# Last down projection of a two-layer encoder trunk: Strassen's seven products in two passes

## The chip, the cores and the metric

The kernel runs on one core of one Trainium2 chip. The metric is the device time of one execution in microseconds. The engines are PE (TensorE, matmul; its weight loads are shown as PEld), DVE (VectorE), ACT (ScalarE), POOL (GpSimd) and SP (SyncE, which here only issues DMAs). SBUF is the memory that all engines read; PE writes to the eight banks of PSUM.

## The reference, cut to what matters

512 positions of 1024 channels go through two layers, each a token mixer and a gated feed-forward (FFN), and a last RMS norm:

```
def conv_glu_ffn(xn, w_up, conv_w, conv_b, w_down):     # w_up 1024 x 5632, w_down 2816 x 1024
    h = xn @ w_up
    hc = conv_b + sum(hp[:, j:j + s] * conv_w[j] for j in range(3))   # hp: h padded by two positions
    gate, up = jnp.split(hc, 2, axis=-1)
    return (jax.nn.silu(gate) * up) @ w_down
...
    h = h + conv_glu_ffn(rmsnorm(h, norm2_g[l]), w_up[l], conv_w[l], conv_b[l], w_down[l])
return rmsnorm(h, final_g)
```

All of it is float32. The change touches the second layer's FFN, from the activation to the last norm.

## The kernel before, in words

**Split matmuls.** A float32 product is made of three matmuls of operands that are rounded for PE: high x high, high x low, low x high. ACT rounds a block to its high part (a copy to another type), DVE subtracts this from the block and gets the low part. Weights come by DMA into `raw` (four slots of 1024 columns); ACT writes `whi` (L1009), DVE writes `wlo` (L1362), two slots each. All engines work through lists of their own, with semaphores between them: `w_lo` counts low parts, `used` counts units whose matmuls are done.

**The FFN.** The 2816 hidden channels are 22 chunks of 128. A unit of the up projection is 24 matmuls of 512 positions (8 input chunks x 3, L655 to L657) into one of the four `dense` banks, and two units (gate and up) make a pair, one chunk of activations. For each pair DVE evacuates both banks (L1643), ACT and DVE do the three conv taps and the gate (L1192, L1649, L1652, L1660, L1664), ACT rounds the activations (L1213) and DVE subtracts (L1671). In each layer this is done in two halves: up projection of 12 chunks, down projection of these, then 10 chunks. A down unit has weights on the stationary side and positions as columns, and its result is added to `h`.

**The last half.** In the second half of the last layer (`down_last`) positions are on partitions: the activations are the stationary side, the weights the moving one (L925 to L927), in ten units of two chunks x 512 output channels: five for the left 512 channels, five for the right. Each unit has 4 tiles (128 positions each) x 2 chunks x 3 = 24 matmuls; the last tile of the last unit is made in two halves of 256 columns (L937 to L939). The residual `h` is turned by PE (L911, 32 transposes) and copied by ACT (L1231) into `y_sum`. DVE adds the banks (L1727, L1847, L1854), and squares, root and reciprocal of the norm follow tile by tile. POOL multiplies the left halves by the gain (L1887); otherwise it only adds squares (L1870). SP loads a down unit when the low part of the unit four back is there.

The split on ACT and on DVE:

```
fn(whi[:, s, 0:cols], raw[:, r, 0:cols], ACT.Copy).then_inc(w_hi.sem, 1)
ve.tensor_tensor(wlo[:, s, 0:cols], raw[:, r, 0:cols], whi[:, s, 0:cols].bitcast(F32), ALU.subtract)
```

## Time and profile before

| what | value |
|---|---|
| median of three executions | 1467.76 us (1467.6 to 1468.1) |
| span of the profiled execution | 1465.1 us |
| time of the profiled execution itself | not listed apart from the three above |
| PE busy | 1456.5 us (99%) |
| DVE, ACT, POOL busy | 964.0, 671.7, 45.8 us |
| HBM read | 136.52 MB, 95 GB/s over the span |

The span runs from the first to the last instruction of the profiled execution. A matmul's recorded duration (390 ns) overlaps that of the next, since matmuls are pipelined; the distance of two starts is what one takes of PE. A row of a timeline has the start, the duration, the engine, the line, and in brackets the idle time ahead with what ended it.

### The profile page before, as it was taken

The numbers are of one execution on the slowest core, as the hardware profiler recorded it, in microseconds if no ns is written. First come the engines' busy times: TensorE is split into PE (matmuls) and PEld (weight loads), VectorE is DVE, ScalarE is ACT, GpSimd is POOL, SyncE is SP. The second block draws the span as 40 slices with busy tenths as digits, with TensorE's granted clock in tenths as the row PEclk, the third lists the DMA queues.
The fourth block names the chain that finished last, engine by engine and source line by source line (L and its number), as shares of the span: only waits on it lengthen the run. The fifth ranks groups of instructions, "written<-read, shape, count | busy, mean of one in ns | idle before, by whom it ended". The sixth has DMA issues, their size and how long they took to land.

```text
span 1465.1 us, 19634 instructions
## 1 busy us (share of the span) xinstructions
PE 1456.5 (99%) x7055; PEld 1205.3 (82%) x7055; DVE 964.0 (66%) x1625; ACT 671.7 (46%) x1153; POOL 45.8 (3%) x34
## 2 busy tenths in 40 slices
PE   9999999999999999999999999999999999999998
PEld 7888888888888888888888888888888888888886
DVE  7877667655787734776477776665658776357753
ACT  8655555443544422343474555544344443234434
POOL 0000000002100000000200000000030000000001
PEclk9999999999999999999999999999999999999999
DMA  6322222232333233322432222222323322332331
GB/s 249 92 68 92 82 59 86 73 104 83 116 100 100 75 98 115 97 86 79 129 128 87 78 82 66 73 87 76 117 89 101 97 90 82 105 111 90 100 106 67
DMA packets 43673, 139.67 MB, mean 95 GB/s; under 512 B 5824, under 2 KB 5952, under 8 KB 43344
## 3 DMA queue, kind: packets, MB, share of 16 engines
q1 hardware_dynamic: 43024, 137.73, 29.8%
q8 instruction: 46, 0.75, 0.2%
q10 hardware_dynamic: 576, 0.97, 0.2%
q14 instruction: 27, 0.22, 0.0%
HBM read 136.52 MB, written 2.10 MB: 95 GB/s over the span
## 4 chain that ended last, share of the span: by engine, by line
PE 96%; DVE 2%; ACT 1%; issue 0%; DMA 0%; DVEq 0%; ACTq 0%
PE dense L655 28%; PE dense L656 28%; PE dense L657 28%; PE turned L738 2%; PE branch L765 1%; PE dense L925 1%; PE dense L927 1%; PE dense L926 1%; PE dense L670 1%; PE dense L672 1%; PE dense L671 1%; PE scores L730 1%; PE scores L727 1%; PE branch L751 1%; ACT tmp L1163 0%
## 5 line engine op out<-in xcount | busy, mean ns | idle before, releaser
L655 PE MATMUL dense<-hg,whi 128*128 128x512 f32 x1304 | 515.7, 395 | 0.2
L657 PE MATMUL dense<-hg,wlo 128*128 128x512 f32 x1304 | 508.3, 390 | 0.0
L656 PE MATMUL dense<-hg,whi 128*128 128x512 f32 x1304 | 507.9, 390 | 0.0
L1009 ACT ACTIVATE whi<-raw 128x1024 fp32r<-128x1024 f32 (+3 forms) x268 | 264.3, 986 | 435.1 <-PE dense L657 408.5
L1362 DVE TENSOR_TENSOR wlo<-raw,whi 128x1024 fp32r<-128x1024 f32 (+3 forms) x268 | 304.7, 1137 | 194.7 <-ACT whi L1009 192.9
L655 PEld LDWEIGHTS dense<-hg,whi 128*128 128x128 f32 x1304 | 245.4, 188 | 52.1 <-DVE wlo L1362 2.6
L657 PEld LDWEIGHTS dense<-hg,wlo 128*128 128x128 f32 x1304 | 244.8, 188 | 52.1
L656 PEld LDWEIGHTS dense<-hg,whi 128*128 128x128 f32 x1304 | 245.1, 188 | 48.2 <-issue 0.2
L655 PE MATMUL dense<-act,whi 128*128 128x512 f32 x528 | 207.2, 392 | 0.0
L657 PE MATMUL dense<-act,wlo 128*128 128x512 f32 x528 | 205.6, 389 | 0.0
L656 PE MATMUL dense<-act,whi 128*128 128x512 f32 x528 | 205.5, 389 | 0.0
L655 PEld LDWEIGHTS dense<-act,whi 128*128 128x128 f32 x528 | 99.1, 188 | 21.4 <-DVE wlo L1362 0.7
L657 PEld LDWEIGHTS dense<-act,wlo 128*128 128x128 f32 x528 | 99.1, 188 | 20.8
L656 PEld LDWEIGHTS dense<-act,whi 128*128 128x128 f32 x528 | 99.2, 188 | 19.8
L1213 ACT ACTIVATE act<-v 128x512 f32 (+1 forms) x44 | 27.8, 633 | 127.6 <-DVE v L1664 127.6
L1643 DVE TENSOR_TENSOR q<-dense,rt 128x512 f32<-128x512 f32 x88 | 60.8, 691 | 38.6 <-PE dense L657 38.6
L1192 ACT ACTIVATE k<-q,conv 128x512 f32<-128x512 f32 x88 | 70.5, 801 | 14.8 <-DVE q L1643 14.8
L1652 DVE SCALAR_TENSOR_TENSOR k<-q,conv,k 128x512 f32<-128x512 f32 x88 | 66.1, 752 | 11.3 <-DVE k L1649 4.7
L1606 DVE TENSOR_TENSOR tmp<-dense,rt 128x512 f32<-128x512 f32 x48 | 33.1, 689 | 57.2 <-PE dense L657 57.0
L1649 DVE SCALAR_TENSOR_TENSOR k<-q,conv,k 128x512 f32<-128x512 f32 x88 | 65.6, 745 | 2.2 <-ACT k L1192 1.8
L1135 ACT ACTIVATE probT<-turned 128x128 f32<-128x128 f32 (+3 forms) x64 | 27.9, 436 | 53.8 <-PE turned L738 53.5
L1122 ACT ACTIVATE prob<-prob,nmx 128x128 f32<-128x128 f32 (+3 forms) x64 | 36.0, 562 | 26.2 <-DVE nmx L1511 25.8
(221 smaller groups left out, 1361.0 us busy)
## 6 DMA issues: line engine op xcount, KB each, us to landing
raw<-in_w_up SPq DMA_DIRECT2D x88, 512.0 KB, 3.5
raw<-in_w_gate SPq DMA_DIRECT2D x48, 512.0 KB, 3.5
raw<-in_w_in SPq DMA_DIRECT2D x26, 512.0 KB, 3.5
raw<-in_w_down SPq DMA_DIRECT2D x32, 384.0 KB, 3.0
raw<-in_w_out SPq DMA_DIRECT2D x16, 512.0 KB, 3.5
raw<-in_w_down SPq DMA_DIRECT2D x16, 320.0 KB, 2.9
raw<-in_w_down_last SPq DMA_DIRECT2D x10, 512.0 KB, 3.5
raw<-in_w_v SPq DMA_DIRECT2D x8, 512.0 KB, 3.5
```

The source lines that it names most:

```text
L655: mm(out, a, xhi, start=start, stop=False)
L656: mm(out, a, xlo, start=False, stop=False)
L657: return mm(out, b, xhi, start=False, stop=stop)
L738: last = nc.tensor.transpose(bank_t[:, j * P:(j + 1) * P], prob[i % NPROB][:, j * P:(j + 1) * P], ident[:, :])
L1009: fn(whi[:, s, 0:cols], raw[:, r, 0:cols], ACT.Copy).then_inc(w_hi.sem, 1)
L1122: fn(prob[i % NPROB][:, 0:w], prob[i % NPROB][:, 0:w], ACT.Exp, bias=nmx[:, r:r + 1], accum_out=sums[:, r:r + 1]).then_inc(s_exp.sem, 1)
L1192: fn(cv[i][jj], hpad[i][jj][:, 2:HP], ACT.Identity, scale=cpar(l, i * FF + pair, 2), bias=cpar(l, i * FF + pair, 3)).then_inc(tap2.sem, 1)
L1362: ve.tensor_tensor(wlo[:, s, 0:cols], raw[:, r, 0:cols], whi[:, s, 0:cols].bitcast(F32), ALU.subtract).then_inc(w_lo.sem, 1)
L1606: ve.tensor_tensor(tmp[u[2] % 2][:, :], b[:, :], rt[:, :], ALU.mult).then_inc(gate_x.sem, 1)
L1643: ve.tensor_tensor(hpad[i][jj][:, 2:HP], bank[2 * jj + i][:, :], rt[:, :], ALU.mult).then_inc(hp.sem, 1)
L1649: ve.scalar_tensor_tensor(out=cv[i][jj], in0=hpad[i][jj][:, 1:HP - 1], scalar=cpar(l, i * FF + pair, 1), in1=cv[i][jj], op0=ALU.mult, op1= ...
L1652: ve.scalar_tensor_tensor(out=cv[i][jj], in0=hpad[i][jj][:, 0:S], scalar=cpar(l, i * FF + pair, 0), in1=cv[i][jj], op0=ALU.mult, op1=ALU.a ...
```

## The change

**The scheme.** In the last layer the FFN isn't halved any more: all 22 chunks are projected up in one go, then all are projected down with positions on partitions. The positions are taken in two halves of 256, the hidden chunks in 11 pairs (even and odd chunk), the output channels in two halves of 512, so every pair is a product of 2 x 2 blocks. Strassen's scheme makes it with seven products of sums of blocks where eight were needed. Seven sums over all pairs, with two tiles each, don't fit into eight banks, so there are two passes over the weights: `p1`, `p5`, `p6`, `p4` in the first, then `p7`, `p2`, `p3`. Each product is 2 tiles x 3 matmuls of 512 columns.

**Sums of operands.** POOL makes the sums of weight blocks, in place in the raw weights: three per pair in the first pass (L2058, L2061, L2063), one in the second (L2070). It also makes those of activation blocks: two of 256 columns per pair (L2051, L2053) during the up projection (the last pair's behind the third pair's weights), and one of 512 per pair in the second pass (L2073). The raw activations stay in SBUF; DVE's subtraction and ACT's rounding of activations leave the up projection. Both are done on the sums instead, in `last_hi` (ACT) and `last_lo` (DVE, L1841): per pair five pieces of 1024, 512, 256, 1024 and 256 columns in the first pass, four of 512, 512, 1024 and 256 in the second.

**Buffers.** Operands have two sets: set 0 in `whi`, `wlo` and `probT`, set 1 in `hg`, the input of the up projection. Raw weights have three: two in `raw`, one in `hg`. A piece of pair q is rounded once PE is through with a product of pair q - 2. The weights of a pair are 1 MB or 768 KB, each in two transfers, issued by SP when the low part of the pair three back is there.

**Folds.** DVE adds the products to each other and to `y_sum`: four folds behind the splits of the second pass's first pair, then two per pair for five pairs, the rest at the end. The residual is turned and copied during the first up units. At the end the last two pairs are taken together, tile by tile, so that the norm of the first tiles runs beside the last matmuls.

```diff
-LAST_GROUPS = HALVES[1] // 2
-LAST_UNITS = 2 * LAST_GROUPS
+KP = FF // 2
+FIRST_PASS, SECOND_PASS = ("p1", "p5", "p6", "p4"), ("p7", "p2", "p3")
+FIRST_ENDS = ("p1", "p6", "p5", "p4")
...
+LAST_W = {"p1": 0, "p5": S, "p6": 2 * S, "p4": 3 * S, "p2": 0, "p3": S, "p7": 2 * S}
+LAST_X = {"p1": 0, "p6": H2, "p5": 2 * H2, "p4": 3 * H2, "p3": 0, "p7": H2, "p2": 2 * H2}
+SPLITS_1 = ("w01", "x01", "x2", "w23", "x3")
+SPLITS_2 = ("w2", "x01", "w01", "x2")
+NEEDS = {"p1": "x01", "p5": "x2", "p6": "w23", "p4": "x3", "p7": "x01", "p2": "x2", "p3": "x2"}
...
+FOLDS = [("u", 0), ("u", 1), ("v", 0), ("v", 1)]
+LATE_FOLDS = [("w", 0), ("w", 1), ("u21", 0), ("u21", 1), ("v12", 0), ("v12", 1), ("v22", 0), ("v22", 1), ("p4", 0), ("p4", 1)]
...
+        w_ops = [[whi[:, :, :].rearrange("p s n -> p (s n)"), wlo[:, :, :].rearrange("p s n -> p (s n)")],
+                 [hg_flat[:, 0:4 * S], hg_flat[:, 4 * S:8 * S]]]
+        x_ops = [[probT_r[:, 0:2 * S], probT_r[:, 2 * S:4 * S]], [hg_flat[:, 8 * S:10 * S], hg_flat[:, 10 * S:12 * S]]]
+        raw_last = [raw_flat[:, 0:4 * S], raw_flat[:, 4 * S:8 * S], hg_f[:, 12 * S:16 * S]]
...
             def load_down_last(l):
-                for u in range(LAST_UNITS):
-                    f = DOWN0[1] + u
-                    s = f % RAW
-                    sp.wait_ge(w_lo.sem, w_lo.at(l, NMIX + f - RAW))
-                    sp.dma_start(raw[:, s, :], A["w_down_last"][u]).then_inc(raw_in[s], 16)
-                    if u == RAW:
-                        sp.wait_ge(used.sem, used.at(l, NMIX + DOWN0[1] - 1))
+                for q_ in range(2 * KP):
+                    if q_ < 2:
+                        sp.wait_ge(w_lo.sem, w_lo.at(l, NMIX + NUP - 3 + 2 * q_))
+                    elif q_ == 2:
+                        sp.wait_ge(used.sem, used.at(l, NMIX + NUP - 1))
+                    else:
+                        sp.wait_ge(last_l, split_at(q_ - 3, "w23" if q_ - 3 < KP else "w01"))
+                    src = A["w_last1"][q_] if q_ < KP else A["w_last2"][q_ - KP]
+                    end = 4 * S if q_ < KP else 3 * S
+                    sp.dma_start(raw_last[q_ % 3][:, 0:2 * S], src[:, 0:2 * S]).then_inc(last_in[q_ % 3], 16)
+                    sp.dma_start(raw_last[q_ % 3][:, 2 * S:end], src[:, 2 * S:end]).then_inc(rest_in[q_ % 3], 16)
+                    if q_ == KP:
...
+            def tile(q_, x, t, start, stop, to=None, cols=slice(0, S)):
+                at = LAST_W[x]
+                a, b = [w_ops[q_ % 2][i][:, at + cols.start:at + cols.stop] for i in range(2)]
+                at = LAST_X[x] + t * P
+                x_hi, x_lo = [x_ops[q_ % 2][i][:, at:at + P] for i in range(2)]
+                to = bank_of[x][t][:, cols] if to is None else to
+                mm(to, x_hi, a, start=start, stop=False)
+                mm(to, x_hi, b, start=False, stop=False)
+                return mm(to, x_lo, a, start=False, stop=stop)
...
             def down_last(l):
...
-                for u in range(LAST_GROUPS):
-                    pe.wait_ge(w_lo.sem, w_lo.at(l, NMIX + DOWN0[1] + u))
-                    for t in range(T):
-                        if u == 0:
-                            pe.wait_ge(hp.sem, hp.at(l, 2 * FF - NBANK + t))
-                        last = tile(0, u, t, u == LAST_GROUPS - 1)
-                        if u == LAST_GROUPS - 1 and t < T - 1:
-                            last.then_inc(fin_mm, 1)
-                    last.then_inc(used.sem, 1)
-                    if u == 1:
-                        pe.wait_ge(h_mid.sem, h_mid.at(l, C - 1))
-                        for t in range(T):
-                            turn_residual(t, 0)
...
+                for q_ in range(2 * KP - 2):
+                    for x in order_of(q_):
+                        pe.wait_ge(last_l, split_at(q_, NEEDS[x]))
+                        if q_ == 0 and x == "p1":
+                            pe.wait_ge(fin_res, 2 * T)
+                        if q_ == 0 and x in ("p6", "p4"):
+                            pe.wait_ge(hp.sem, hp.at(l, NUP - 3 if x == "p6" else NUP - 1))
+                        for t in range(2):
+                            if q_ == KP and x == "p7":
+                                pe.wait_ge(copied, t + 1)
+                            elif q_ == KP:
+                                pe.wait_ge(fold, FOLD_AT[("v" if x == "p2" else "u", t)])
+                            last = tile(q_, x, t, q_ in (0, KP), q_ == KP - 1)
+                            if q_ == KP - 1 and t == 0:
+                                last.then_inc(tile_a, 1)
+                        last.then_inc(last_p, 1)
+                ends = (2 * KP - 2, 2 * KP - 1)
+                for x in SECOND_PASS[0:2]:
+                    for t in range(2):
+                        for q_ in ends:
+                            pe.wait_ge(last_l, split_at(q_, NEEDS[x]))
+                            last = tile(q_, x, t, False, q_ == ends[1])
+                        last.then_inc(tile_b, 1)
+                for q_ in ends:
+                    last = tile(q_, "p3", 0, False, q_ == ends[1])
+                last.then_inc(tile_b, 1)
+                tile(ends[0], "p3", 1, False, False)
+                tile(ends[1], "p3", 1, False, True, cols=slice(0, 2 * P)).then_inc(tile_b, 1)
+                pe.wait_ge(fold, FOLD_AT[("p4", 1)])
+                tile(ends[1], "p3", 1, True, True, to=bank[2][:, 0:2 * P], cols=slice(2 * P, S)).then_inc(tile_b, 1)
...
+                        if l == L - 1:
+                            pe.wait_ge(rms.sem, rms.at(l, 1))
+                            for t in range(T):
+                                turn_residual(t, j)
...
+            def last_hi(l, q_, what):
+                first = q_ < KP
+                s, r = q_ % 2, raw_last[q_ % 3]
+                if q_ >= 2:
+                    x = {"w01": "p5", "x01": "p6", "x2": "p5", "w23": "p4", "x3": "p4"}[what] if q_ < KP else order_of(q_ - 2)[-1]
+                    act.wait_ge(last_p, product_at(q_ - 2, x))
+                elif what[0] == "w":
+                    act.wait_ge(used.sem, used.at(l, NMIX + NUP - (2 if (q_, what) == (0, "w01") else 1)))
+                elif q_ == 1:
+                    act.wait_ge(used.sem, used.at(l, NMIX + NUP - 1))
+                if what[0] == "w":
+                    act.wait_ge(last_in[q_ % 3], 16 * (q_ // 3 + 1))
+                    act.wait_ge(w_sums, 3 * q_ + (1 if what == "w01" else 3) if first else 3 * KP + q_ - KP + 1)
+                elif first and what != "x3":
+                    act.wait_ge(pair_sum, 2 * q_ + 2)
+                elif first:
+                    act.wait_ge(glu.sem, glu.at(l, 2 * q_ + 1))
+                elif what == "x01":
+                    act.wait_ge(x_sums, q_ - KP + 1)
+                fn(last_to(q_, what, 0), last_from(q_, what), ACT.Copy).then_inc(last_h, 1)
...
+                conv_tap2(l, 0, 1, last)
+                for q_ in range(2 * KP):
+                    for what in splits_of(q_):
+                        last_hi(l, q_, what)
+                        if (q_, what) == (0, "w23"):
+                            gated(l, 0, last, 1)
...
+                to = x_raw[:, dsl(pair, 1), :].rearrange("p c s -> p (c s)") if l == L - 1 else th[jj]
...
+            def last_lo(q_, what):
+                dve.wait_ge(last_h, split_at(q_, what))
+                ve.tensor_tensor(last_to(q_, what, 1), last_from(q_, what), last_to(q_, what, 0).bitcast(F32),
+                                 ALU.subtract).then_inc(last_l, 1)
...
+                if x == "u":
+                    dve.wait_ge(copied, t + 1)
+                    ve.tensor_tensor(u_sum[t], w_sum[t], bank_of["p6"][t][:, :], ALU.add).then_inc(fold, 1)
+                elif x == "v":
+                    ve.tensor_tensor(v_sum[t], u_sum[t], bank_of["p5"][t][:, :], ALU.add).then_inc(fold, 1)
+                else:
+                    dh, i = dest[x]
+                    what = add[x][t] if x in add else bank_of[x[0:2]][t][:, :]
+                    ve.tensor_tensor(y_sum[dh][i], y_sum[dh][i], what,
+                                     ALU.subtract if x == "p4" else ALU.add).then_inc(fold, 1)
...
+                late = list(LATE_FOLDS)
+                for q_ in range(2 * KP):
+                    for what in splits_of(q_):
+                        last_lo(q_, what)
+                        if (q_, what) == (0, "x2"):
+                            taps(l, 0, 0, last, 1)
+                            hp_evac(l, 0, 1, last, 1)
+                    if q_ == 1:
+                        gated(l, 0, last, 1)
+                    if q_ == KP:
+                        for x, t in FOLDS:
+                            fold_in(x, t)
+                    if q_ > KP:
+                        for x, t in late[0:2]:
+                            fold_in(x, t)
+                        late = late[2:]
...
+            def activation_sums(l, p):
+                pool.wait_ge(glu.sem, glu.at(l, 2 * p + 1))
+                nc.gpsimd.tensor_tensor(s1_of(p), x_quarter(p, Q_S2), x_quarter(p, Q_A22), ALU.add).then_inc(pair_sum, 1)
+                pool.wait_ge(pair_sum, 2 * p + 1)
+                nc.gpsimd.tensor_tensor(x_quarter(p, Q_S2), s1_of(p), x_quarter(p, Q_A11), ALU.subtract).then_inc(pair_sum, 1)
+            def first_sums(q_):
+                b11, t1, t2, t4 = [raw_last[q_ % 3][:, i * S:(i + 1) * S] for i in range(4)]
+                pool.wait_ge(last_in[q_ % 3], 16 * (q_ // 3 + 1))
+                nc.gpsimd.tensor_tensor(t1, t1, b11, ALU.subtract).then_inc(w_sums, 1)
+                pool.wait_ge(rest_in[q_ % 3], 16 * (q_ // 3 + 1))
+                pool.wait_ge(w_sums, 3 * q_ + 1)
+                nc.gpsimd.tensor_tensor(t2, t2, t1, ALU.subtract).then_inc(w_sums, 1)
+                pool.wait_ge(w_sums, 3 * q_ + 2)
+                nc.gpsimd.tensor_tensor(t4, t2, t4, ALU.subtract).then_inc(w_sums, 1)
+            def second_sums(q_):
+                p = q_ - KP
+                b22, t3 = [raw_last[q_ % 3][:, i * S:(i + 1) * S] for i in (1, 2)]
+                pool.wait_ge(last_in[q_ % 3], 16 * (q_ // 3 + 1))
+                pool.wait_ge(rest_in[q_ % 3], 16 * (q_ // 3 + 1))
+                nc.gpsimd.tensor_tensor(t3, b22, t3, ALU.subtract).then_inc(w_sums, 1)
+                if p >= 2:
+                    pool.wait_ge(last_l, split_at(q_ - 2, "x01"))
+                nc.gpsimd.tensor_tensor(pair(tmp[q_ % 2][:, :]), pair(x_quarter(p, Q_A12, 2)),
+                                        x_quarter(p, Q_S2).unsqueeze(1).to_broadcast([P, 2, H2]),
+                                        ALU.subtract).then_inc(x_sums, 1)
+            for p in range(KP - 1):
+                activation_sums(L - 1, p)
+            for q_ in range(2 * KP):
+                if q_ < KP:
+                    first_sums(q_)
+                else:
+                    second_sums(q_)
+                if q_ == 2:
+                    activation_sums(L - 1, KP - 1)
...
```

The order of the instructions shows what stands between what. POOL before, from the squares of the first layer's FFN to its end (`q<-prob,tab` is the gain on the left halves):

```order
L1866 COPY prob<-probT 128x512
L1870 TENSOR_TENSOR prob<-prob,probT 128x512 x7
L1866 COPY prob<-probT 128x512
L1870 TENSOR_TENSOR prob<-prob,probT 128x512 x7
L1887 TENSOR_TENSOR q<-prob,tab 128x512 x4
L233 UNCONDITIONAL_BRANCH
```

Now, the third and the fourth pair of the first pass (`act_f` is the raw activations, `hg_f` the third raw buffer):

```order
L2058 TENSOR_TENSOR hg_f<-hg_f 128x512
L2061 TENSOR_TENSOR hg_f<-hg_f 128x512
L2063 TENSOR_TENSOR hg_f<-hg_f 128x512
L2051 TENSOR_TENSOR q<-act_f 128x256
L2053 TENSOR_TENSOR act_f<-q,act_f 128x256
L2058 TENSOR_TENSOR raw<-raw 128x512
L2061 TENSOR_TENSOR raw<-raw 128x512
L2063 TENSOR_TENSOR raw<-raw 128x512
```

All of these are new: three sums of 512 columns for each pair, and the last pair's activation sums behind those of the third pair.

DVE, in the last down projection: before, from the last up pair's taps and gate on.

```order
L1660 SCALAR_TENSOR_TENSOR v<-v,k 128x512
L1664 SCALAR_TENSOR_TENSOR v<-v,k 128x512
L1362 TENSOR_TENSOR wlo<-raw,whi 128x1024
L1671 TENSOR_TENSOR act<-v,act 128x512
L1362 TENSOR_TENSOR wlo<-raw,whi 128x1024 x3
L1727 TENSOR_TENSOR prob<-prob,dense 128x512 x4
L1362 TENSOR_TENSOR wlo<-raw,whi 128x1024 x4
L1730 TENSOR_SCALAR sums<-mx,consts 128x4
```

Now, the seventh and eighth pair of the first pass (`wlo` and `probT_r` are set 0, `hg` is set 1):

```order
L1841 TENSOR_TENSOR wlo<-raw,whi 128x1024
L1841 TENSOR_TENSOR probT_r<-act_f,probT_r 128x512
L1841 TENSOR_TENSOR probT_r<-q,probT_r 128x256
L1841 TENSOR_TENSOR wlo<-raw,whi 128x1024
L1841 TENSOR_TENSOR probT_r<-act_f,probT_r 128x256
L1841 TENSOR_TENSOR hg<-raw,hg 128x1024
L1841 TENSOR_TENSOR hg<-act_f,hg 128x512
L1841 TENSOR_TENSOR hg<-q,hg 128x256
L1841 TENSOR_TENSOR hg<-raw,hg 128x1024
L1841 TENSOR_TENSOR hg<-act_f,hg 128x256
```

One subtraction of 1024 columns per 24 matmuls has become five subtractions of 3072 columns in all.

DVE in the second pass, its second and third pair with the folds behind them (L1868):

```order
L1841 TENSOR_TENSOR wlo<-raw,whi 128x512
L1841 TENSOR_TENSOR probT_r<-tmp,probT_r 128x512
L1841 TENSOR_TENSOR wlo<-raw,whi 128x1024
L1841 TENSOR_TENSOR probT_r<-act_f,probT_r 128x256
L1868 TENSOR_TENSOR prob<-prob,k 128x512 x2
L1841 TENSOR_TENSOR hg<-raw,hg 128x512
L1841 TENSOR_TENSOR hg<-tmp,hg 128x512
L1841 TENSOR_TENSOR hg<-raw,hg 128x1024
L1841 TENSOR_TENSOR hg<-act_f,hg 128x256
L1868 TENSOR_TENSOR prob<-prob,v 128x512 x2
```

Where four additions of banks stood between two units, each pair has two folds; eight of the ten in this pass read two blocks of SBUF (`k` and `v` hold the first pass's sums).

## Rows read from the trace of the kernel before

**Rows 1.** The page: the span, and busy time of each engine.
```profile
span 1465.1 us, 19634 instructions
PE 1456.5 (99%) x7055; PEld 1205.3 (82%) x7055; DVE 964.0 (66%) x1625; ACT 671.7 (46%) x1153; POOL 45.8 (3%) x34
```

**Rows 2.** Windows of the last layer: busy PE, PEld, DVE, ACT, POOL; clock, DMA share, GB/s.
```profile
1200.00:1300.00 100.00, 100.00 (x443) 82.81 (x442) 48.83 (x60) 28.67 (x36) 0.00 (x0) 1.00 0.31 95
1375.00:1397.00 22.00, 22.00 (x99) 18.22 (x98) 17.35 (x23) 9.39 (x13) 0.00 (x0) 1.00 0.30 96
1397.00:1425.00 28.00, 28.00 (x134) 23.40 (x133) 11.72 (x14) 10.56 (x15) 0.00 (x0) 1.00 0.35 113
```

**Rows 3.** Waits of the weight loads from 1190 us on: all there are.
```profile
PEld dense L925 <- DVE wlo L1362: 0.2, 1, 0.2
```

**Rows 4.** Timeline of PE in the last down: start us, us, engine, line.
```profile
1448.05 0.39 PE L925 MATMUL dense<-whi,act 128*128 128x512 f32 x1
1448.73 0.39 PE L925 MATMUL dense<-whi,act 128*128 128x512 f32 x1
```

**Rows 5.** Groups of PE by form, from 1190 us: one of three lines each.
```profile
L655 PE MATMUL dense<-act,whi 128*128 128x512 f32 x96 | 37.3, 389 | 0.0
L925 PE MATMUL dense<-whi,act 128*128 128x512 f32 x78 | 30.6, 392 | 0.0
```

**Rows 6.** Groups of ACT by form, from 1190 us.
```profile
L1009 ACT ACTIVATE whi<-raw 128x1024 fp32r<-128x1024 f32 x35 | 37.0, 1056 | 74.3 <-PE dense L657 53.6 <-PE dense L927 20.8
L1211 ACT ACTIVATE v<-k 128x512 f32<-128x512 f32 x14 | 8.6, 616 | 0.0
```

**Rows 7.** Timeline of DVE in an up pair.
```profile
1320.42 1.23 DVE L1362 TENSOR_TENSOR wlo<-raw,whi 128x1024 fp32r<-128x1024 f32 x1 [0.82 <-ACT whi L1009]
1321.56 0.68 DVE L1671 TENSOR_TENSOR act<-v,act 128x512 f32 x1
1322.16 0.74 DVE L1649 SCALAR_TENSOR_TENSOR k<-q,conv,k 128x512 f32<-128x512 f32 x1
```

**Rows 8.** POOL's sums by line: min, median, max in ns.
```profile
L1870 POOL TENSOR_TENSOR prob<-prob,probT x21: 1287/1854/1859, 341.5 to 1096.9; 128x512 f32<-128x512 f32 x21
L1887 POOL TENSOR_TENSOR q<-prob,tab x4: 1295/1296/2271, 1427.2 to 1430.9; 128x512 f32<-128x512 f32 x4
```

**Rows 9.** DMA issues: count, KB each, us to landing.
```profile
raw<-in_w_down_last SPq DMA_DIRECT2D x10, 512.0 KB, 3.5
raw<-in_w_br_b SPq DMA_DIRECT2D x8, 256.0 KB, 2.6
```

**Rows 10.** Timeline of DVE and POOL at three meetings.
```profile
372.98 1.23 DVE L1362 TENSOR_TENSOR wlo<-raw,whi 128x1024 fp32r<-128x1024 f32 x1 [0.47 <-ACT whi L1009]
373.55 1.81 POOL L1870 TENSOR_TENSOR prob<-prob,probT 128x512 f32<-128x512 f32 x1 [2.97 <-ACT probT L1025]
374.12 1.78 DVE L1389 SCALAR_TENSOR_TENSOR hg<-h,first,hg 128x512 fp32r<-128x512 f32 x1
...
733.14 1.30 POOL L1870 TENSOR_TENSOR prob<-prob,probT 128x512 f32<-128x512 f32 x1 [0.64 <-ACT probT L1025]
733.71 1.28 DVE L1389 SCALAR_TENSOR_TENSOR hg<-h,first,hg 128x512 fp32r<-128x512 f32 x1 [1.31 <-ACT hg L1019]
...
1428.12 0.69 DVE L1727 TENSOR_TENSOR prob<-prob,dense 128x512 f32<-128x512 f32 x1 [0.51 <-PE dense L927]
1430.63 1.41 DVE L1362 TENSOR_TENSOR wlo<-raw,whi 128x1024 fp32r<-128x1024 f32 x1 [0.47 <-ACT whi L1009]
```

**Rows 11.** Timeline of DVE behind the last up unit.
```profile
1401.65 1.23 DVE L1362 TENSOR_TENSOR wlo<-raw,whi 128x1024 fp32r<-128x1024 f32 x1 [0.46 <-ACT whi L1009]
1402.80 0.75 DVE L1649 SCALAR_TENSOR_TENSOR k<-q,conv,k 128x512 f32<-128x512 f32 x1
...
1404.97 0.69 DVE L1664 SCALAR_TENSOR_TENSOR v<-v,k 128x512 f32<-128x512 f32 x1
```

**Rows 12.** Timeline, PE's last matmul.
```profile
1458.25 0.28 PE L939 MATMUL scores<-whi,act 128*128 128x256 f32 x1
```

349 lines of the change are left out of this document (191 added, 158 removed).

## The prediction

> **What bounds the kernel now.** I read the busy line first [rows 1]: PE is busy for 99% of the span, DVE for 66%, ACT for 46%, POOL for 3%. Then the stretches of the last layer [rows 2]: PE is busy without a gap in all of them, at a granted clock of 1.00, and the last layer's waits of PE [rows 3] hold one entry, 0.2 us (a name of PEld, the weight load). So PE sets the time, and what a matmul costs is its spacing, not its recorded 389 ns: 443 matmuls in 100 us, and the starts in [rows 4], give 0.2267 us. A change that takes matmuls away gains 0.2267 us for each, as long as the other engines still feed PE in time. In the stretches of the last down projection they do that with ease (DVE 11.7 of 28 us), but in the up stretches DVE is already busy for 17.3 of 22 us.
>
> **Part 1, matmuls.** Before, the last layer's down projection has 3 x 96 matmuls in its first half and 3 x 80 in its second (3 x 78 in the rows, and 12 of half the columns in the last group) [rows 5]: in all 528 of 512 columns, 119.7 us. With the stall of 0.2 us that is 119.9. The 32 transposes of the residual are the same number before and after, only earlier, so I leave them out. After, the first pass has 11 pairs of chunks x 4 products x 2 tiles x 3 = 264 matmuls, the second 11 x 3 x 2 x 3 = 198: 462, or 104.7 us. A pair lasts 24 x 0.2267 = 5.44 us on PE in the first pass and 4.08 us in the second. **The gain on PE alone is 66 x 0.2267 = 15.0 us**, if PE never waits.
>
> **Part 2, what feeds a pair.** For a pair of the first pass ACT rounds 1024 + 512 + 256 + 1024 + 256 columns to the high part and DVE subtracts the same columns to the low part. ACT: 1.06 us for 1024 and 0.62 for 512 [rows 6], so about 0.40 for 256: 3.5 us of 5.44. DVE: a subtraction of 1024 columns takes 1.14 us to the start of the next instruction (1320.42 to 1321.56), one of 512 takes 0.60 (1321.56 to 1322.16) [rows 7]; the line through both puts 256 at 0.33. A pair costs DVE 2 x 1.14 + 0.60 + 2 x 0.33 = 3.54 us. In the second pass (512, 512, 1024, 256) it is 2.67 us of 4.08. Each engine alone would keep up with PE.
> POOL is new in this loop: three 128x512 sums of weights per pair in the first pass, and one sum of weights and one of activations in the second. POOL's 128x512 tensor_tensor takes 1.295 us when nothing is beside it, and a median of 1.854 in the mixer [rows 8]. Alone that is 3.9 us of 5.44 and 2.6 of 4.08, which would also fit.
> The transfers: 512 KB land in 3.5 us and 256 KB in 2.6 [rows 9], 1 us more per 256 KB, so the second half of a pair's 1 MB lands about 2 us behind the first. SP now issues both behind a wait for the low part of the pair three back, and nothing else stands in its queue there but the gain row. Three buffers give a transfer some 10 us and more; I cost it at nothing, and those buffers are the cover.
>
> **Part 3, DVE and POOL together, the term that decides.** [rows 10] shows what happens when they meet. At 733.71 a DVE instruction with two SBUF inputs starts 0.57 us into a POOL sum and takes 1.28 us, not its usual 0.75. At 374.12 one starts behind a POOL sum that had itself been held up by the subtraction before it: 1.78 instead of 0.75, so **DVE stands still for 1.03 us**, and the POOL sum shows 1.81 instead of 1.295. At 1430.63 the very subtraction of this kernel takes 1.41 instead of 1.23 beside the POOL sums, and one of those sums takes 2.271 [rows 8]. At 1428.12 DVE adds a bank of PSUM to SBUF beside a running POOL sum, in its usual 0.69. So the two engines exclude each other whenever DVE reads two SBUF operands, and all the subtractions of the new loop do.
> The Trainium skill (SBUF — State Buffer, Who interferes with whom) says the same and goes further: the loser is blocked for the other's whole instruction. By that each sum would cost DVE its full 1.3 us. The rows say that POOL lets go earlier, 1.10 us into its instruction (733.14 + 1.10 = 734.24 = 733.71 + 0.53). The rule in full is a rival below; the sum here goes by the row.
> So a POOL sum costs DVE 1.03 us when DVE has work queued. First pass: 3.54 + 3 x 1.03 = **6.6 us per pair where PE needs 5.44**. Second pass: 2.67 + 2 x 1.03 = 4.7, and 5.9 with the two folds of a pair, where PE needs 4.08. DVE with POOL, not PE, sets the pace of both passes.
> Bounds of the 1.03: 0.53 where DVE comes late into the sum, 1.10 where it comes at its start. I take 1.03, since a DVE that is behind always has its next subtraction queued, which is the case of 374.12.
>
> **The sum**, from the moment PE ends the up projection (1400.30 in this trace).
> - Start. The last up bank is evacuated and the next 1024 columns are split by 2.5 us after that moment (1401.65 + 1.14) [rows 11]. By then the sums and splits of pair 1 and the sums of pair 2 are done: their raw slots come free some two up units ahead. The second pair's operands lie where the up projection's input was, so they can only be written after that moment. ACT must also do the last conv tap, the tanh and the two quarters of pair 1 first: DVE starts on pair 2 at about 3.9 us.
> - DVE's own work from there: 10 pairs x 3.54 = 35.4; the last up pair's four tap and gate instructions, 2.8 (1402.80 to 1404.97 + 0.60) [rows 11]; 11 x 2.67 = 29.4; 14 folds x 0.60 = 8.4. Together 76.0.
> - POOL's sums in it: 9 pairs x 3 + 11 x 2 = 49, at 1.03: 50.5. The six folds that read PSUM don't exclude POOL, -2.0. The last pair's two sums of 256 columns, 0.5 each, an estimate from half of 1.03: +1.0. Together 49.5.
> - DVE is through with the last split at 3.9 + 76.0 + 49.5 = 129.4 us. Then PE has two products left, eight tiles of 0.68: 134.8. Against that, the last pair's splits wait for PE's end of the pair two back. DVE has split that one at 129.4 - 2 x 2.67 = 124.1 (POOL is through by then), and PE has two products of it left, so its end is 126.8. The last pair's operands can only be split from there: 0.62 + 0.62 on ACT and 0.60 and the hand-overs on DVE, 2.1 us, where PE has 0.7 us of work. So 1.4 are lost, and 12 tiles follow: 126.8 + 1.4 + 8.2 = 136.4. I take **136.0**.
> - The tail. From PE's last matmul at 1458.25 to the end of the span are 6.85 us [rows 1, 12]. It has the same shape after, but the first half tile of the last group is finished only three short matmuls ahead of the end, not six: +0.4.
> So 136.0 - 119.9 + 0.4 = **+16.5 us**. The rest of the last layer (up projection, moved transposes) I cost at nothing: DVE loses its subtraction of activations there (0.60 per pair of units), POOL gains two sums of 256 columns per pair, and the splits are ready some 3 us ahead of the unit that needs them. The second sixteen transposes wait for ACT's copies of the first four banks, 4 x 0.6 us, which have a whole unit of 5.4 us to be done in. If that cover is gone, it costs up to 1 us per pair of units; nothing in the rows speaks for it.
> The profiled execution has a span of 1465.1 us. Its own time isn't among the three shown, whose median 1467.76 lies 2.7 above that span; so I take the profiled execution's time as the median. 1467.8 + 16.5 = **1484.3 us**.
>
> **The rivals.**
> A. PE stays the bound, and the sums vanish in the time in which DVE waits. For it: each engine alone fits, and before the change DVE sits idle for half of the down stretches. Then 1467.8 - 15.0 + 1.4 (the wait for the last pair's operands) + 0.4 = 1454.6. It needs a POOL sum to cost DVE under (5.44 - 3.54) / 3 = 0.63 us. Against it: 1.03 in the nearest case, and both engines queue their work here without pause. This is the case on the other side; it decides by that one price. Chance 0.13.
> B. Only the first pass is bound by the pair of engines. In the second, POOL works ahead during the folds that read PSUM and the second pass takes PE's 44.9 us instead of the 60.5 in the sum: 1484.3 - 15.6 = 1468.7. For it: 4.7 against 4.08 is close. Against it: eight of the folds read two SBUF operands. Chance 0.09.
> C. A sum costs DVE the whole of POOL's instruction, 1.30 instead of 1.03: 49 x 0.27 = 13.2 more, 1497.5. For it are POOL's waits on its own sums, which can leave both engines idle for a moment; against it the 1.03 and 0.53 of [rows 10]. The rule of the Trainium skill on the same page (SBUF — State Buffer, Who interferes with whom) would give this price. Chance 0.10.
> Main case, 0.68: 1484.3, its own range 1478 to 1491 (a sum at 0.90 to 1.15).
>
> **How the numbers follow.** What a measurement of this kernel can tell from no change is 0.2%, 2.9 us: 1464.8 to 1470.7. Faster is A and a little of the main case: 0.14. Same is most of B: 0.06. Slower is the main case, C and the rest of B: 0.80. The range leaves out A and the upper half of C: 1468 to 1497.
>
> **What would show it.** In the profile after: 462 matmuls of the new form (three lines x 154, with the last tile cut in halves); in the first pass PE at some 0.8 of the stretch and one pair every 6.4 to 6.8 us, in the second every 4.7 to 6. PE's waits name DVE's new subtractions, at 20 us or more in total. The 1024-column subtraction shows a mean well above 1.23 us, and POOL's sums one above 1.5. POOL's busy time rises to 130 us or more, with its waits counted into its instructions. I am wrong if the stretches of the passes show PE busy throughout (A), if POOL's sums keep 1.3 us beside DVE's subtractions, or if PE's waits name a transfer or ACT instead.

## The result and the profile after

| | before | after |
|---|---|---|
| median of the runs | 1467.7 us | 1490.8 us (1490.4 to 1491.8) |
| ratio, 95% interval | | 1.0159 [1.0144, 1.0173] |
| profiled execution: span | 1465.1 us | 1488.7 us |
| last matmul of the up projection, its slot's end | 1338.5 (counted back over the matmuls moved behind it) | 1339.05 |
| PE's last matmul, to the end of the span | 6.85 us | 10.6 us |

The change makes the kernel slower by 23 us. The page of the profile after, to be held against [rows 1]:

```profile
span 1488.7 us, 19799 instructions
PE 1453.8 (98%) x6986; PEld 1192.9 (80%) x6986; DVE 1054.7 (71%) x1685; ACT 699.7 (47%) x1206; POOL 155.8 (10%) x111
```

POOL's busy time has risen from 45.8 to 155.8 us. The windows of the last layer (busy PE, PEld, DVE, ACT, POOL; clock, DMA share, GB/s), which answer to [rows 2]: the end of the up projection, the first pass, the second pass, the tail.

```profile
1230.00:1340.00 110.00, 109.21 (x482) 90.12 (x480) 83.83 (x99) 42.48 (x53) 17.54 (x16) 1.00 0.27 92
1340.00:1415.00 75.00, 62.69 (x246) 45.41 (x246) 74.22 (x60) 37.70 (x59) 54.35 (x33) 0.98 0.47 154
1415.00:1472.00 57.00, 47.56 (x190) 35.85 (x190) 56.83 (x60) 25.94 (x44) 31.59 (x19) 0.97 0.38 125
1472.00:1488.70 16.70, 6.39 (x31) 5.20 (x30) 11.48 (x22) 9.65 (x27) 5.17 (x4) 0.79 0.34 127
```

In both passes DVE is busy for 99% of the time and PE for 83%: the bound has moved. Whom the weight loads wait for, from 1338 us on (total, times, longest), where [rows 3] had one entry of 0.2 us:

```profile
PEld scores L1017 <- DVE hg L1841: 9.8, 8, 2.7
PEld scores L1017 <- DVE probT_r L1841: 8.5, 6, 2.1
PEld turned L1017 <- DVE hg L1841: 6.8, 4, 2.4
PEld dense L1017 <- DVE wlo L1841: 5.8, 6, 1.3
```

These four and two smaller entries (3.2 and 1.0 us) name DVE's subtractions (L1841); what is left are 0.7 us in which PE waited for nothing that the profile shows. Neither a transfer nor ACT is in the list. A steady pair of the first pass, DVE and then POOL (start, us, engine, line):

```profile
1394.22 1.21 DVE L1841 TENSOR_TENSOR hg<-raw,hg 128x1024 fp32r<-128x1024 f32 x1
1395.36 1.51 DVE L1841 TENSOR_TENSOR hg<-act_f,hg 128x256 fp32r<-128x256 f32 x1
1396.79 2.31 DVE L1841 TENSOR_TENSOR wlo<-hg_f,whi 128x1024 fp32r<-128x1024 f32 x1
1399.03 1.77 DVE L1841 TENSOR_TENSOR probT_r<-act_f,probT_r 128x512 fp32r<-128x512 f32 x1
...
1394.37 2.22 POOL L2058 TENSOR_TENSOR raw<-raw 128x512 f32<-128x512 f32 x1 [2.42 <-DMA raw<-in_w_last]
1396.73 1.29 POOL L2061 TENSOR_TENSOR raw<-raw 128x512 f32<-128x512 f32 x1
1398.10 2.15 POOL L2063 TENSOR_TENSOR raw<-raw 128x512 f32<-128x512 f32 x1
```

The first row shows what 1024 columns take with POOL shut out: 1.21. The third takes 2.31, and 256 columns take 1.51 where they take 0.41 alone. Each sum of POOL adds 1.10 us to one subtraction of DVE, three times per pair; and the POOL sums that start beside a running subtraction are held up in turn (2.22 and 2.15, not 1.29). Where pairs begin on PE, in the first pass and in the second:

```profile
1394.02 0.50 PE L1017 MATMUL scores<-hg 128*128 128x512 f32 x1
...
1400.85 0.50 PE L1017 MATMUL scores<-whi,probT_r 128*128 128x512 f32 x1 [1.09 <-DVE probT_r L1841]
...
1458.62 0.39 PE L1017 MATMUL scores<-whi,probT_r 128*128 128x512 f32 x1
...
1463.49 0.39 PE L1017 MATMUL scores<-hg 128*128 128x512 f32 x1
```

The first two are 6.83 us apart, which is 3.54 + 3 x 1.10 to 0.01. The last two, pairs of the second pass without folds, are 4.87 apart, which is 2.67 + 2 x 1.10.

The tail, DVE and then POOL:

```profile
1476.21 1.81 DVE L2002 SCALAR_TENSOR_TENSOR q<-rel,stat,tab 128x512 f32<-128x512 f32 x1
1478.85 1.67 DVE L2002 SCALAR_TENSOR_TENSOR q<-rel,stat,tab 128x512 f32<-128x512 f32 x1
...
1483.16 0.41 DVE L2021 TENSOR_TENSOR rel<-rel,dense 128x256 f32<-128x256 f32 x1
...
1476.18 1.29 POOL L2090 TENSOR_TENSOR q<-prob,tab 128x512 f32<-128x512 f32 x1 [0.36 <-DVE prob L1868]
1478.70 1.27 POOL L2090 TENSOR_TENSOR q<-prob,tab 128x512 f32<-128x512 f32 x1 [1.22 <-DVE prob L1868]
```

PE's last matmul starts at 1478.11, and the fold that needs it (L2021) only at 1483.16. POOL's products with the gain, which ran at 1427 to 1431 us before the change [rows 8], far ahead of the end, now stand in the tail and hold two of DVE's output instructions back by 1.0 us each.

### The profile page after: what moved, and what is told of

Read it like the earlier page. It is cut to its first block, busy times and chain, and to the rows that moved or that the text cites. A ratio compares the mean times of both kernels' runs of the same rounds, so it can differ in the third digit from the quotient of the medians.

```text
span 1488.7 us, 19799 instructions
## 1 busy us (share of the span) xinstructions
PE 1453.8 (98%) x6986; PEld 1192.9 (80%) x6986; DVE 1054.7 (71%) x1685; ACT 699.7 (47%) x1206; POOL 155.8 (10%) x111
## 4 chain that ended last, share of the span: by engine, by line
PE 86%; DVE 10%; ACT 2%; issue 1%; DMA 0%; ACTq 0%; DVEq 0%
PE dense L751 25%; PE dense L753 25%; PE dense L752 25%; DVE hg L1841 3%; DVE wlo L1841 2%; DVE probT_r L1841 2%; PE turned L834 2%; PE branch L861 1%; PE dense L766 1%; PE dense L768 1%; PE dense L767 1%; PE scores L826 1%; PE scores L823 1%; PE branch L847 1%; DVE prob L1868 0%
## 5 line engine op out<-in xcount | busy, mean ns | idle before, releaser
L1088 ACT ACTIVATE whi<-raw 128x1024 fp32r<-128x1024 f32 (+3 forms) x242 | 240.5, 994 | 428.9 <-PE dense L753 423.2
L1492 DVE TENSOR_TENSOR wlo<-raw,whi 128x1024 fp32r<-128x1024 f32 (+3 forms) x242 | 280.1, 1157 | 132.0 <-ACT whi L1088 130.1
L751 PE MATMUL dense<-act,whi 128*128 128x512 f32 x432 | 169.9, 393 | 0.0
L753 PE MATMUL dense<-act,wlo 128*128 128x512 f32 x432 | 168.3, 390 | 0.0
L752 PE MATMUL dense<-act,whi 128*128 128x512 f32 x432 | 168.1, 389 | 0.0
L751 PEld LDWEIGHTS dense<-act,whi 128*128 128x128 f32 x432 | 81.1, 188 | 17.7 <-DVE wlo L1492 0.7
L753 PEld LDWEIGHTS dense<-act,wlo 128*128 128x128 f32 x432 | 81.1, 188 | 16.9
L752 PEld LDWEIGHTS dense<-act,whi 128*128 128x128 f32 x432 | 81.2, 188 | 16.3
```

What stands on the lines that cost most here:

```text
L751: mm(out, a, xhi, start=start, stop=False)
L752: mm(out, a, xlo, start=False, stop=False)
L753: return mm(out, b, xhi, start=False, stop=stop)
```

## The experiments

Theory: DVE and POOL exclude each other while both read SBUF, each sum of POOL costs DVE 1.1 us, and this makes DVE the bound. Rivals: the transfers are late; POOL's queue is the bound; the price is only that of DVE's own work. All variants start from the changed kernel. Pairs are counted from 0 here, as in the code. The kernel before ran beside them, at 1468.2 (the first four), 1467.5 (the next four) and 1467.7 (the last three).

**1. tiny_sums.** All of POOL's 512-column sums stay in their places with their waits, one column wide; the sums are left out, so the products are of other numbers.

```
-nc.gpsimd.tensor_tensor(t1, t1, b11, ALU.subtract)
+nc.gpsimd.tensor_tensor(t1[:, 0:1], t1[:, 0:1], b11[:, 0:1], ALU.subtract)
...
```

> Leaves out POOL's operand sums in both passes: the 55 sums of 512 columns are made one column wide, with every wait and signal kept. Theory (DVE and POOL exclude each other, and together they set the pace): DVE has 80 us of its own work behind the up projection, PE 105, so PE becomes the bound: a pair every 5.4 us in the first pass and 4.1 in the second, DVE's 1024-column subtraction at 1.23 us; the time falls from 1490.8 by about 31 to some 1459 (1456 to 1463). Rival (DVE's own added subtractions and folds set the pace, or ACT's): no more than 5 us are gained. Rival (transfers): no change.

Measured: 1459.9 us (1459.4 to 1460.3), ratio to before 0.994 [0.993, 0.996]. Its windows of the first and the second pass:

```profile
1340.00:1400.00 60.00, 58.52 (x257) 47.66 (x256) 45.84 (x63) 39.55 (x62) 18.07 (x35) 1.00 0.59 206
1400.00:1438.00 38.00, 38.00 (x169) 31.50 (x168) 33.45 (x50) 21.67 (x36) 6.00 (x16) 1.00 0.51 166
```

PE has no gap in the second pass, and the pairs start 5.44 and 4.08 us apart. The sums cost some 31 us; without them the scheme wins 8, not 15, as the end of the up projection (0.8 us later), the start of the passes (2.2), the last pairs (1.7) and the tail (3.8) take their part.

**2. small_loads.** From the fourth pair on, every transfer brings 256 columns; the sums and splits run over whatever is in the buffers, so most of the weights are left out.

```
-sp.dma_start(raw_last[q_ % 3][:, 0:2 * S], src[:, 0:2 * S])
+end1 = 2 * S if q_ < 3 else H2
+end = end if q_ < 3 else 2 * S + H2
+sp.dma_start(raw_last[q_ % 3][:, 0:end1], src[:, 0:end1])
```

> From the fourth pair on, both transfers of a pair bring 256 columns instead of 1024 (or 512), so most weights are left out and the rest of the buffer is stale. POOL waits 38 us in total for these transfers in the profile. Theory (exclusion): POOL waits only because the buffer is given back late by DVE, so the time stays within 2 us of 1490.8. Rival (transfers set the pace of POOL and so of the passes): 10 us or more are gained.

Measured: 1493.6 us (1493.4 to 1494.6), ratio 1.018 [1.016, 1.019]. Its transfers (count, KB, us to landing), then those of the changed kernel:

```profile
raw<-in_w_last SPq DMA_DIRECT2D x26, 128.0 KB, 2.3
```
```profile
raw<-in_w_last SPq DMA_DIRECT2D x23, 512.0 KB, 3.9
```

The data land 1.6 us earlier, and the kernel is 2.8 us slower. So the transfers aren't the cause, though POOL "waits for DMA" for 38 us in the changed kernel: it waits there because DVE hands the buffers on late. Why it got slower can be read from the two traces: from 1339 to 1472 us DVE's instructions run 54.3 us longer in all than they do alone, and 50.9 in the changed kernel. In the second pass both sums of a pair now meet a subtraction, and the pairs with two folds take 6.06 us, which is 2.67 + 2 x 1.10 + 2 x 0.60. Its three stretches of half clock (see below; the changed kernel has two) aren't the reason, as tail_order has three as well and isn't slower.

**3. x_sums_dve.** The second pass's eleven sums of activations move to DVE.

```
+if what == "x01" and KP <= q_ + 1 < 2 * KP:
+    dve.wait_ge(pair_sum, 2 * KP)
+    dve.wait_ge(last_l, split_at(q_, "x01"))
+    x_sum(q_ + 1)
```

> Only the second pass's activation sums (11 of 512 columns) move from POOL to DVE, behind the subtraction of x01 of the pair before; the result is the reference's. Theory (exclusion): each costs DVE 0.60 instead of the 1.10 that it stood still, 11 x 0.50 = 5.5 us less: 1485.3 (1483 to 1487). Rival (POOL is the slow engine by itself, with its waits): each saves its full 1.3 to 1.7 us, 14 us or more. Rival (DVE's own load): 11 x 0.6 = 6.6 us more, 1497.

Measured: 1490.6 us (1490.2 to 1491.3), ratio 1.015 [1.014, 1.017]: no gain. DVE over a pair of the second pass:

```profile
1456.51 0.68 DVE L1841 TENSOR_TENSOR probT_r<-tmp,probT_r 128x512 fp32r<-128x512 f32 x1
1457.30 0.69 DVE L1873 TENSOR_TENSOR tmp<-act_f 128x512 f32<-128x512 f32 x1
1457.90 1.22 DVE L1841 TENSOR_TENSOR wlo<-raw,whi 128x1024 fp32r<-128x1024 f32 x1
1459.04 1.52 DVE L1841 TENSOR_TENSOR probT_r<-act_f,probT_r 128x256 fp32r<-128x256 f32 x1
...
1461.09 0.68 DVE L1841 TENSOR_TENSOR hg<-tmp,hg 128x512 fp32r<-128x512 f32 x1
```

A pair without folds is 4.58 us now (1456.51 to 1461.09): 2.67 of splits, 0.60 for the sum, 1.10 for the one sum left on POOL, and 0.19 of idle ahead of L1873, because I had made it wait for the subtraction just before it. That is 0.3 less than 4.87, not 0.5. Over the whole second pass the gain is smaller still. In the changed kernel its 22 sums don't hold DVE for 22 x 1.10 = 24.2 us but for 21.1: three of them ran beside folds that read PSUM, and these three cost 0.3 us together. One of them, POOL and then DVE:

```profile
1450.41 1.48 POOL L2073 TENSOR_TENSOR tmp<-act_f 128x512 f32<-128x512 f32 x1
1450.67 1.27 DVE L1868 TENSOR_TENSOR prob<-prob,dense 128x512 f32<-128x512 f32 x2
```

In x_sums_dve the 11 sums left on POOL hold DVE for 11.0 us, and it spends 6.6 on its own sums and 2.1 on the waits ahead of them. So 1.4 us are gained, not 5.5, and the up projection ends 0.8 us later in this execution. The theory's price of 1.10 was right for a sum that meets a subtraction, and too high for the average sum of this pass. Neither rival (14 us gained, 6.6 lost) fits.

**4. all_sums_dve.** The weight sums of all pairs but the first move too, one behind each of the splits x01, x2 and w23 of the pair before; in the second pass behind x2.

```
+if q_ + 1 < KP and what in ("x01", "x2", "w23"):
+    weight_sum(q_ + 1, ("x01", "x2", "w23").index(what))
+if KP <= q_ + 1 < 2 * KP and what == "x2":
+    weight_sum(q_ + 1, 0)
```

> All operand sums of 512 columns but the three of the first pair move from POOL to DVE, between its subtractions, one pair ahead; the result is the reference's. Theory (exclusion): 52 sums at 0.60 of DVE instead of 1.10 of standstill, so DVE needs 5.3 us per pair in the first pass, just under PE's 5.44, and 3.9 in the second: 1468 (1464 to 1472). Rival (DVE's own load sets the pace already): 52 x 0.6 = 31 us more, above 1515.

Measured: 1475.9 us (1475.3 to 1476.4), ratio 1.005 [1.004, 1.007]. 15 us come back. That is less than the 23 of the theory. The first pass runs at PE's 5.44 per pair but for its first three, but most pairs of the second take 4.9 to 5.3. ACT there waited 2.5 to 2.9 us per pair for the weight sum that stood last in DVE's order, and DVE then waited for ACT. At the last pairs PE stopped for 3.90 us and came back slower:

```profile
1455.00 0.51 PE L1018 MATMUL scores<-hg 128*128 128x512 f32 x1 [3.90 <-DVE hg L1845]
...
1456.48 0.63 PE L1019 MATMUL scores<-wlo,probT_r 128*128 128x512 f32 x1
1456.90 0.63 PE L1020 MATMUL scores<-whi,probT_r 128*128 128x512 f32 x1
```

**5. sums_early.** The same, with the weight sum behind w2 and the activation sum behind w01, the needless wait gone, and three tiles of the last pair but one ahead of the last pair's.

```
-if KP <= q_ + 1 < 2 * KP and what == "x2":
+if KP <= q_ + 1 < 2 * KP and what == ("x2" if q_ < KP else "w2"):
...
+for e, x, t in ((0, "p7", 0), (0, "p7", 1), (0, "p2", 0), (1, "p7", 0), (1, "p7", 1), (1, "p2", 0),
+                (0, "p2", 1), (1, "p2", 1)):
```

> As all_sums_dve (VectorE makes every 512-column sum but the first pair's three), with three things moved: in the second pass the weight sum for the next pair stands right behind the first split and the activation sum behind the third, so that ScalarE's roundings never wait for them; the activation sum no longer waits for VectorE's own last subtraction; and TensorE takes three products of the last pair but one ahead of the first of the last pair, instead of one. Theory (VectorE's own work decides once GpSimd takes nothing): VectorE needs 3.54 + 3 x 0.60 = 5.34 us per pair in the first pass, under TensorE's 5.44; 2.67 + 2 x 0.60 = 3.87 in the second, under TensorE's 4.08; and about 5.1 in the five pairs with two folds. So 1459.9 (the kernel with tiny sums) + 5 x 1.05 = 1465.2 us (1462 to 1468.5), under the kernel before, and no stretch of half clock behind the last pairs. Rival: the granted clock falls whenever VectorE is the bound for some pairs, and the time stays at all_sums_dve's 1475.9 whatever the order.

Measured: 1469.8 us (1469.4 to 1470.6), ratio 1.0016 [1.0007, 1.0025]. Pairs take 5.44 in the first pass but for its first three, 5.08 with two folds, 4.08 without. Two of its windows, the five pairs with folds and the last ones:

```profile
1425.00:1430.00 5.00, 4.60 (x19) 3.14 (x19) 5.00 (x9) 2.43 (x5) 0.00 (x0) 1.00 0.49 159
...
1440.00:1445.00 5.00, 5.00 (x23) 4.14 (x23) 4.91 (x9) 3.31 (x6) 0.00 (x0) 1.00 0.46 157
```

Of the 4.6 us over my sum, 4.2 lie in pairs 0 to 2, which take 7.06, 8.50 and 7.18 where tiny_sums has 6.06, 6.85 and 5.59. In the first two DVE does the last up pair's conv, gate and evacuation beside its sums. Pair 2 is another case: PE starts it after a wait of 2.85 us and then waits for nothing, but part of it runs at half clock.

```profile
1355.07 0.50 PE L1018 MATMUL scores<-whi,probT_r 128*128 128x512 f32 x1 [2.85 <-DVE probT_r L1845]
...
1362.25 0.39 PE L1018 MATMUL scores<-hg 128*128 128x512 f32 x1
```
```profile
1355.00:1360.00 5.00, 4.93 (x15) 3.89 (x16) 5.00 (x8) 2.94 (x5) 0.60 (x1) 0.66 0.15 39
```

The rival (the clock falls whenever DVE is the bound) is out: DVE is busy throughout the window from 1425, PE for 92% of it, and the clock is 1.00.

**6. tiny_gain.** POOL's four products with the gain are one column wide; that product of half of the output's columns is left out.

```
-nc.gpsimd.tensor_tensor(y_gained[t], y_sum[0][t], gain_row[:, 0:S], ALU.mult)
+nc.gpsimd.tensor_tensor(y_gained[t][:, 0:1], y_sum[0][t][:, 0:1], gain_row[:, 0:1], ALU.mult)
```

> The changed kernel with GpSimd's four multiplications by the gain in the tail one column wide (the product with the gain of half of the output's columns is left out, all else is as in the changed kernel). If they hold VectorE's last two scalar_tensor_tensor back by their reads, as the tail's timeline shows (1.81 and 1.67 us instead of 0.75), the time falls by 2.0 us, to 1488.8 us (1488 to 1489.6), and those two take 0.75 each. Rival: the tail is set by the chain of ScalarE's statistics and the stores, and the time stays at 1490.8 (within 0.5).

Measured: 1488.7 us (1488.4 to 1488.8), ratio 1.014 [1.013, 1.016]; 2.1 us less than the changed kernel. The two instructions that took 1.81 and 1.67:

```profile
1476.43 0.75 DVE L2002 SCALAR_TENSOR_TENSOR q<-rel,stat,tab 128x512 f32<-128x512 f32 x1
...
1478.01 0.75 DVE L2002 SCALAR_TENSOR_TENSOR q<-rel,stat,tab 128x512 f32<-128x512 f32 x1
```

**7. late_gate.** The last pair's two activation sums stand behind pair 4's weight sums on POOL, not behind pair 2's.

```
-if q_ == 2:
+if q_ == 4:
     activation_sums(L - 1, KP - 1)
```

> The changed kernel, but the two activation sums of the last chunk pair stand behind the weight sums of pair 4 on GpSimd's queue instead of behind pair 2's, so that they don't wait 5.2 us for VectorE's gate. Theory (VectorE and GpSimd take turns, and what VectorE loses is the number of sums by 1.1 us, wherever they stand): GpSimd gets ahead by up to 5 us and then waits for transfers instead; 1490.8 within 1.0. Rival (GpSimd's queue is the bound of the first pass and the wait is lost): 1485.6 us.

Measured: 1491.1 us (1490.2 to 1491.7), ratio 1.016 [1.014, 1.018]. In the changed kernel those sums hold POOL's queue up:

```profile
1353.85 1.64 POOL L2051 TENSOR_TENSOR q<-act_f 128x256 f32<-128x256 f32 x1 [5.22 <-DVE act_f L1795]
```

The 5.22 us cost the kernel next to nothing: the second pass begins at 1420.20 there and at 1419.66 here, and the time is the same. POOL's queue isn't the bound; what counts is how often it reads.

**8. pool_fill.** The 512-column sums become fills with a constant: same outputs, nothing read; the sums are left out.

```
-nc.gpsimd.tensor_tensor(t1, t1, b11, ALU.subtract)
+nc.gpsimd.memset(t1, 1.0)
...
```

> The changed kernel with GpSimd's 55 512-column sums of the two passes turned into fills with a constant: the same outputs are written at the same places of the queue, and nothing is read (the sums are left out, so the products are of other numbers). If it is the reading of two SBUF inputs on both engines that excludes them, VectorE's splits keep their lone durations and the time is that of the kernel with sums one column wide, 1459.9 us (1458 to 1463). Rival: any access of GpSimd to SBUF holds VectorE back for the instruction's length, or writes count as well: 1475 us or more.

Measured: 1459.5 us (1459.4 to 1459.5), ratio 0.995 [0.993, 0.996], as with sums one column wide. POOL's fills by line (min/median/max in ns) and the window of the second pass:

```profile
L2058 POOL MEMSET raw<- x8: 522/526/530, 1323.9 to 1379.9; 128x512 f32 x8
...
1400.00:1438.00 38.00, 38.00 (x169) 31.23 (x167) 32.66 (x49) 22.19 (x37) 7.97 (x16) 1.00 0.50 165
```

Neither engine holds the other: the fills vary by 8 ns.

**9. pool_copy.** The sums become copies of one input; the sums are left out.

```
-nc.gpsimd.tensor_tensor(t1, t1, b11, ALU.subtract)
+nc.gpsimd.tensor_copy(t1, b11)
...
```

> The changed kernel with GpSimd's 55 512-column sums turned into copies of one of their inputs: one SBUF input is read and the same output written (the sums are left out, so the products are of other numbers). The fills, which read nothing, cost VectorE nothing (1459.5 us). Theory: a read of one input excludes VectorE's two-input subtractions just as two do, for as long as the copy runs; the fill ran 0.53 us, and if the copy runs about as long, VectorE needs 3.54 + 3 x 0.5 = 5.0 us per pair, under TensorE's 5.44, and the time is 1460 to 1464 us with VectorE's splits visibly longer than alone (a 1024-column one some 1.7 instead of 1.23 us where they meet). Rival 1: only the second input is fetched over the shared path, and no split is longer: 1459.5 within 0.5 and means of 1.09 us. Rival 2: a copy holds as long as a sum (1.1 us): 1488 us or more.

Measured: 1463.1 us (1462.9 to 1463.8), ratio 0.997 [0.996, 0.998]. DVE and POOL in a pair of the first pass:

```profile
1374.41 1.21 DVE L1841 TENSOR_TENSOR wlo<-raw,whi 128x1024 fp32r<-128x1024 f32 x1
1375.55 0.83 DVE L1841 TENSOR_TENSOR probT_r<-act_f,probT_r 128x256 fp32r<-128x256 f32 x1
1376.30 1.63 DVE L1841 TENSOR_TENSOR hg<-raw,hg 128x1024 fp32r<-128x1024 f32 x1
1377.85 1.09 DVE L1841 TENSOR_TENSOR hg<-act_f,hg 128x512 fp32r<-128x512 f32 x1
...
1376.23 0.62 POOL L2061 COPY hg_f<-hg_f 128x512 f32<-128x512 f32 x1
```

Each copy holds DVE for 0.42 us (1.63 for 1.21, 0.83 for 0.41, 1.09 for 0.68). So it is the reading that excludes, with one input as with two, and the price goes with the length of the read. Three per pair make 3.54 + 1.26 = 4.80, under PE's 5.44, so the first pass keeps PE's pace. Of the 3.6 us over the fills, 1.8 lie in three pairs with folds, which take 4.61 to 4.72 us, not 4.08, and most of the rest at the start.

**10. early_tail** (on sums_early) and **11. tail_order** (on the changed kernel): DVE folds p3 ahead of the outputs, ACT squares ahead of its second output.

```
-final_out(1, 3)
 fold_in("p3", 0)
 bias_of(3, 1)
 fold_in("p3", 1)
-final_out(2, 0)
+final_out(1, 3)
...
+final_out(2, 0)
 final_out(3, 1)
```

> sums_early with the tail in another order: on VectorE the folds of p3 (and the last 256 columns, as soon as they are there) stand ahead of the outputs of the second, third and fourth tiles of positions, and ScalarE's squares of the right halves stand ahead of its second output. In sums_early VectorE was behind in the tail: TensorE's last matmul started at 1456.8 us, but the fold that needs it at 1462.8, behind two outputs of 1.81 and 1.66 us that GpSimd's gain products held back. Theory: the last fold comes some 3 us earlier, the statistics of the last tile run beside the outputs, and the end comes 2 us earlier: 1467.9 us (1466.5 to 1469.3), no longer slower than the kernel before. Rival: ScalarE, busy 9 of the tail's 11 us in the rows, takes over as the bound of the tail: 1469.8 within 0.5.

> The changed kernel with only the tail's order changed, as in early_tail (all sums stay on GpSimd). Theory (VectorE is behind in the tail, whatever the passes did): 1.5 us less, 1489.3 us (1488.2 to 1490.3). Rival (the outputs only change places): 1490.8 within 0.5.

Measured: early_tail 1468.3 us (1468.2 to 1469.5), ratio 1.0006 [0.9997, 1.0015]; tail_order 1490.3 us (1489.4 to 1492.0), ratio 1.016 [1.014, 1.017]. The first gains 1.6 us, the second 0.5, within its spread and less than the 1.5 expected; both spans show 1.0 us less between PE's last matmul and the end (10.6 for 11.6, and 9.6 for 10.6). early_tail, the best version that computes everything, can't be told from the kernel before.

## Why the prediction was right, and where it was off

- **Part 1 held.** PE's work is as counted: where nothing hinders it, pairs are 5.44 and 4.08 us apart (tiny_sums).
- **Part 2 held.** DVE's 3.54 and 2.67 us per pair are to be read off the steady pairs, and neither ACT nor a transfer sets the pace (small_loads). POOL stood 5.22 us behind the last gate, which cost nothing (late_gate).
- **The start was wrong**, by 2.4 us. I had "the sums of pair 2" done by PE's end of the up projection and DVE at the splits of pair 2 (the second pair) from 3.9 us on. It began them 6.3 us after 1339.05:

```profile
1345.36 2.15 DVE L1841 TENSOR_TENSOR hg<-raw,hg 128x1024 fp32r<-128x1024 f32 x1
```

  The second pair's weights were issued at 1331.19, 7.9 us ahead of PE's end and not two up units (10.9), and POOL's sums of them, up to 1339.76, held pair 1's splits: 2.02 us for 1.22, then 2.10 for 1.02. In tiny_sums, without these sums, DVE begins pair 2 at 4.2 us. The up projection itself ended 0.5 us late, which I had costed at nothing. It is as late in tiny_sums, so the weight sums aren't the cause, which stays open.
- **Part 3, the deciding term, was right in mechanism and a little small in size.** I took 1.03 us per sum from an instruction that came just behind the sum's start; where a sum meets a subtraction it measures 1.10, the upper of the two bounds. In all, DVE's instructions from 1345.36 on run 50.5 us longer than they do alone, where I had 49.5: the higher price was partly made up by more sums that cost nothing than I had counted, beside folds that read PSUM. PE needed 139.2 us, not 136.0. DVE ended its last split at 133.1, not 129.4: 2.4 from the start, 1.0 from the sums and 0.2 of idle time. PE's work behind that took 6.1, not 6.6.
- **Rival B is out**: the second pass took 58.0 us on PE (1420.20 to 1478.2), not 44.9.
- **The rule in full** (the Trainium skill, SBUF — State Buffer, Who interferes with whom): DVE and POOL share a pair of ports under an exclusive lock, and the loser waits for the whole instruction. The trace agrees but for a part: POOL's sum runs 1.295 us and holds DVE for 1.10, a copy of 0.62 us holds it for 0.42: about 0.2 us less than the whole in both. Rival C, built on that price, is out. The same section of the Trainium skill says that DVE with two SBUF inputs contends with POOL's reads and not with its writes. By that, the trace agrees: the fills cost nothing, the copies 0.42 us each.
- **The tail was wrong**: I gave it 0.4 us, as "it has the same shape"; it took 3.8. Before, the first half of the output columns was complete 28 us ahead of PE's last matmul (1430.2 of 1458.25), with POOL's products at 1427 to 1431 [rows 8]. In the new scheme all quarters of the output are finished by the last two products, so both halves' folds, squares and gain products stand in the tail. The gain products make 2.0 us of it (tiny_gain); the order of DVE's work some 1.0 (early_tail); the rest, 0.8, is open. The tail is as long in tiny_sums (1458.5 - 1447.84 = 10.7), so the backlog of the passes has no part in it.
- **The sum**: +3.2 (PE's end), +3.3 (tail), +0.5 (start), and 0.8 less since the profiled execution's own time, 1490.55, lies 1.9 over its span and not 2.7, make +6.2. The median is 0.25 above that execution: 6.45 of the 6.5 us by which 1490.8 lies over 1484.3.
- **Rival A** asked for a sum under 0.63 us. With copies at 0.42 that case came to pass, and the kernel was faster than before. But its 1454.6 was too good: even with sums at nothing the time is 1459.9.

## What to carry to other kernels

Before work goes to POOL beside a DVE that subtracts or adds two SBUF operands, count its reads: a 128x512 sum cost DVE 1.10 us here where DVE does the same sum itself in 0.60. POOL was no second engine but a dearer one. Only its fills were free, and those sums that ran beside an instruction with a PSUM operand. And a scheme that saves matmuls by finishing all outputs at once moves their folding, statistics and scaling into the tail: cost it from the list of what is no longer done early.
